# Self-attention's long units: two exponentials, the mask on VectorE, and the row maximum in two parts

## What was changed

For units with more than 512 scores in a row: TensorE no longer adds the mask, and it signals after the first 512 scores. VectorE takes the maximum of these 512, waits for the rest, adds the mask to the last 128 columns in PSUM, takes the maximum of the rest and then the minimum of the two negated maxima. ScalarE takes the exponential in two instructions, each with its own sum, and signals after the first; TensorE may transpose the first four blocks at that signal. The two sums are added before the reciprocal. Short units stay as they were.

```diff
+def long_units(n):
+    return sum(unit(m)[1] >= 4 for m in range(n))
...
+        esum_4 = at("esum_4", G2 + 4096, [P, 2, NBLK // 2])
+        nmx_2 = at("nmx_2", G2 + 4128, [P, 4])
...
                             dst = ps[:, 2 * (n % 2) + j // 4, 0:w]
-                            edge = j + 4 > i
+                            edge = j + 4 > i and i < 4
                             last = pe.matmul(dst, q[0:DQ, i * P:(i + 1) * P], k[0:DQ, j * P:j * P + w],
                                              start=True, stop=not edge)
+                            if i >= 4 and j == 0:
+                                last.then_inc(s_ps_4, 1)
                             if edge:
                                 last = pe.matmul(ps[:, 2 * (n % 2) + j // 4, w - P:w], ident_h[:, :], future[:, :],
                                                  start=False, stop=True)
...
                         i = unit(n)[1]
-                        pe.wait_ge(s_exp, here(s_exp, n + 1))
                         for part, j0 in enumerate(range(0, i + 1, 4)):
+                            if part == 0 and i >= 4:
+                                pe.wait_ge(s_exp_4, here(s_exp_4, long_units(n + 1)))
+                            else:
+                                pe.wait_ge(s_exp, here(s_exp, n + 1))
                             m = chunks_before(n) + part
                             if m >= 2:
                                 pe.wait_ge(pt_sb, here(pt_sb, m - 1))
...
                             act.wait_ge(pt_ps, here(pt_ps, chunks_before(n - 1)))
-                        act.activation(prob[:, n % 2, 0:w], banks(2 * (n % 2))[:, 0:w], ACT.Exp,
+                        first = 0
+                        if w > HT:
+                            first = HT
+                            act.activation(prob[:, n % 2, 0:HT], ps[:, 2 * (n % 2), :], ACT.Exp,
+                                           bias=stat(nmx, n), accum_out=stat(esum_4, n)).then_inc(s_exp_4, 1)
+                        act.activation(prob[:, n % 2, first:w], banks(2 * (n % 2))[:, first:w], ACT.Exp,
                                        bias=stat(nmx, n), accum_out=stat(esum, n)).then_inc(s_exp, 1)
...
                     def row_max(n):
+                        w = (unit(n)[1] + 1) * P
+                        scored = banks(2 * (n % 2))
+                        if w > HT:
+                            col = 2 * (n % 2)
+                            dve.wait_ge(s_ps_4, here(s_ps_4, long_units(n + 1)))
+                            dve.tensor_reduce(nmx_2[:, col:col + 1], scored[:, 0:HT], AX.X, ALU.max, negate=True)
+                            dve.wait_ge(s_ps, here(s_ps, n + 1))
+                            link(dve.tensor_tensor(scored[:, w - P:w], scored[:, w - P:w], future[:, :], ALU.add))
+                            link(dve.tensor_reduce(nmx_2[:, col + 1:col + 2], scored[:, HT:w], AX.X, ALU.max, negate=True))
+                            dve.tensor_tensor(stat(nmx, n), nmx_2[:, col:col + 1], nmx_2[:, col + 1:col + 2], ALU.min).then_inc(s_max, 1)
+                            return
                         dve.wait_ge(s_ps, here(s_ps, n + 1))
-                        w = (unit(n)[1] + 1) * P
-                        dve.tensor_reduce(stat(nmx, n), banks(2 * (n % 2))[:, 0:w], AX.X, ALU.max, negate=True).then_inc(s_max, 1)
+                        dve.tensor_reduce(stat(nmx, n), scored[:, 0:w], AX.X, ALU.max, negate=True).then_inc(s_max, 1)

                     def recip_sums(hf):
                         dve.wait_ge(s_exp, here(s_exp, 8 * hf + 8))
+                        if hf % 2:
+                            link(dve.tensor_tensor(esum[:, :, 4:NBLK], esum[:, :, 4:NBLK], esum_4[:, :, :], ALU.add))
                         dve.reciprocal(rinv[:, :, :], esum[:, :, 4 * (hf % 2):4 * (hf % 2) + 4]).then_inc(r_inv, 1)
```

More of the change, by code:

```diff
@@ L169 @@
              "t_ready1": 16, "mean_ps": 6, "gate_ps": 4, "dt_ps": 1, "first_qk_ps": 6, "v_ps": 8,
-             "s_ps": 64, "side_ps": 66, "pt_ps": 96, "o_ps": 16, "mix_col": 3, "x_done": 24, "xs_ps": 8,
+             "s_ps": 64, "s_ps_4": 32, "side_ps": 66, "pt_ps": 96, "o_ps": 16, "mix_col": 3, "x_done": 24, "xs_ps": 8,
              "xpt_ps": 8, "xo_ps": 16, "c21_ps": 1, "u_done": 256, "p_done": 105, "h_hi": 24, "sq_ready": 24,
              "softplus_a": 2, "norm_done": 3, "bc_done": 6, "act_done": 8, "gate_done": 4, "lru_a": 4, "first_qk_act": 8,
-             "k_rope": 2, "k_rope_1": 2, "v_done": 8, "s_exp": 64, "side_act": 42, "pt_sb": 96, "mix_hi": 6, "mix_ln": 1, "mix_gt": 4, "mix_rstd": 3, "mg_hi": 1,
+             "k_rope": 2, "k_rope_1": 2, "v_done": 8, "s_exp": 64, "s_exp_4": 32, "side_act": 42, "pt_sb": 96, "mix_hi": 6, "mix_ln": 1, "mix_gt": 4, "mix_rstd": 3, "mg_hi": 1,
              "xk_done": 8, "mv_done": 2, "xs_exp": 8, "xpt_sb": 8, "xo_hi": 16, "sum_y": 4, "sum_hi": 16, "hm_sq": 64,
@@ L376, in trunk @@
         s_ps, s_max, s_exp, pt_ps, pt_sb, o_ps = (sem(n) for n in ("s_ps", "s_max", "s_exp", "pt_ps", "pt_sb", "o_ps"))
+        s_exp_4, s_ps_4 = sem("s_exp_4"), sem("s_ps_4")
         r_inv, y_done, y_sq, y_acc = sem("r_inv"), sem("y_done"), sem("y_sq"), sem("y_acc")
```

## The program it belongs to

```python
def one_block(args):                  # 8 blocks of 128 queries
    qi, i = args
    sc = jnp.einsum('bqhd,bkhd->bhqk', qi, k).astype(jnp.float32) * scale
    qpos = i * Q_BLOCK + jnp.arange(Q_BLOCK)
    mask = kpos[None, :] <= qpos[:, None]
    sc = jnp.where(mask[None, None], sc, -jnp.inf)
    p = jax.nn.softmax(sc, axis=-1).astype(v.dtype)
    return jnp.einsum('bhqk,bkhd->bqhd', p, v)
```

## Baseline

| | |
|---|---|
| time, median of 3 runs | 2906.83 us (2905.71 to 2909.55) |
| profiled execution, own time | 2907.68 us |
| its span | 2905.5 us |
| TensorE matmul busy | 2851.7 us, 98% |
| VectorE busy | 1533.3 us, 53% |
| ScalarE busy | 860.8 us, 30% |
| GpSimd busy | 1555.7 us, 54% |
| mean granted TensorE clock | 0.998 of full speed |

### One profiled run, no edit

The page is one execution under the profiler, slowest core; times in us unless marked ns, Lnnn a source line. Parts: engine busy times, 40 slices in busy tenths (PEclk is TensorE's granted clock), DMA queues, the critical chain, the costliest instruction groups (busy, mean ns, idle before and its releaser), DMA issues.

```text
span 2905.5 us, 36839 instructions
## 1 busy us (share of the span) xinstructions
PE 2851.7 (98%) x13294; PEld 2224.1 (77%) x13294; DVE 1533.3 (53%) x1949; ACT 860.8 (30%) x1440; POOL 1555.7 (54%) x1153
## 2 busy tenths in 40 slices
PE   8999999999999999999999999999999999999998
PEld 6766668886878888888887666688878788888886
DVE  8585556014565445554685755650246555545555
ACT  3455553223321111110224655432324111101113
POOL 4333333441487777777644224334315877777776
PEclk9999999999999999999999999999999999999999
DMA  3100011220111111111111000113101111111112
GB/s 135 48 10 5 16 37 51 87 88 15 44 44 58 47 41 56 58 47 43 60 61 37 14 1 16 44 51 109 59 22 44 40 54 58 51 43 50 58 54 77
DMA packets 61423, 140.37 MB, mean 48 GB/s; under 512 B 9232, under 2 KB 11280, under 8 KB 60688
## 3 DMA queue, kind: packets, MB, share of 16 engines
q1 hardware_dynamic: 61328, 139.06, 14.2%
HBM read 134.58 MB, written 4.46 MB: 48 GB/s over the span
## 4 chain that ended last, share of the span: by engine, by line
PE 86%; DVE 6%; POOL 3%; ACT 2%; issue 2%; DMA 1%; SPq 0%; POOLq 0%; DVEq 0%; ACTq 0%
PE ps L1357 23%; PE ps L1341 19%; PE ps L845 17%; PE ps L1213 6%; PE ps L1067 4%; PE ps L1097 2%; PE ps L1269 2%; PE ps L1293 2%; PE ps L1083 2%; PE ps L1228 1%; PE ps L961 1%; PE ps L1244 1%; DVE xbc L1852 1%; PE ps L1163 1%; POOL ring L751 1%
## 5 line engine op out<-in xcount | busy, mean ns | idle before, releaser
L1357 PE MATMUL ps<-hm_h,ring 128*128 128x512 f32 x2048 | 640.8, 391 | 4.5 <-DVE hm_l L2171 4.4
L2179 DVE TENSOR_TENSOR x<-ps,x 128x512 f32<-128x512 f32 x512 | 352.3, 690 | 273.9 <-PE ps L1357 273.3
L748 POOL TENSOR_TENSOR ring<-raw,ones 128x512 fp32r<-128x512 f32 x334 | 349.9, 1048 | 260.6 <-PE ps L1357 204.3
L1357 PEld LDWEIGHTS ps<-hm_h,ring 128*128 128x128 f32 x2048 | 384.5, 188 | 96.9 <-issue 16.5
L751 POOL TENSOR_TENSOR ring<-raw,ring 128x512 fp32r<-128x512 f32 x334 | 433.1, 1297 | 26.1
L845 PE MATMUL ps<-hA,wsp 128*128 128x512 f32 x1920 | 443.2, 392 | 1.1 <-POOL wsp L603 1.0
L600 POOL TENSOR_TENSOR wsp<-raw,ones 128x1024 fp32r<-128x1024 f32 x63 | 124.4, 1974 | 566.7 <-PE ps L845 454.6
L845 PEld LDWEIGHTS ps<-hA,wsp 128*128 128x128 f32 x1920 | 360.4, 188 | 82.0 <-issue 6.3
L1357 PE MATMUL ps<-hm_l,ring 128*128 128x512 f32 x1024 | 398.9, 390 | 0.0
L1341 PE MATMUL ps<-hT,ring 128*128 128x512 f32 x1440 | 331.9, 390 | 0.9 <-POOL ring L751 0.7
L1341 PEld LDWEIGHTS ps<-hT,ring 128*128 128x128 f32 x1440 | 270.3, 188 | 57.6 <-POOL ring L751 1.7
(11 more groups left out here) (308 smaller groups left out, 3940.2 us busy)
## 6 DMA issues: line engine op xcount, KB each, us to landing
raw<-in_weight_tiles SPq DMA_DIRECT2D x248, 256.0 KB, 2.6
raw<-in_weight_tiles SPq DMA_DIRECT2D x108, 512.0 KB, 3.2
outT<-x SPq DMA_DIRECT2D x16, 256.0 KB, 2.2
x<-in_xT SPq DMA_DIRECT2D x3, 1024.0 KB, 10.2
wh<-in_head_weights SPq DMA_DIRECT2D x8, 256.0 KB, 2.7
raw_early<-in_weight_tiles SPq DMA_DIRECT2D x4, 512.0 KB, 3.7
mem_s<-in_memT SPq DMA_DIRECT2D x2, 1024.0 KB, 4.8
x<-in_xT SPq DMA_DIRECT2D x2, 512.0 KB, 5.3
```

What stands on the lines that cost most here:

```text
L748: pool.tensor_tensor(ring[:, slot, 0, :], blk(i), ones[:, 0:1].to_broadcast([P, HT]), ALU.mult).then_inc(op_ready[slot], 1)
L1357: last = pe.matmul(ps[:, bank, :], w[:, part, k, (m % 2) * P:(m % 2 + 1) * P], h[k][:, cols_of(half)], start=(k == 0 and part == 0 and h i ...
L2179: dve.tensor_tensor(xm, ps[:, bank, :], xm, ALU.add).then_inc(x_add, 1)
```

## Measured

The kernel now needs 1.3% more time.

The changed kernel takes 2944.11 us (median; 2943.48 to 2944.78), the kernel before 2906.36 us in the same runs: 37.7 us more, a ratio of 1.0127 with a 95% interval of 1.0115 to 1.0139. That is far outside the forecast range of 2900 to 2921 us. The profiled execution took 2944.78 us, its span 2942.4 us.

The account below looks back on a forecast made before the run. TensorE was taken as the bound, busy 49.00 of 50.00 us in a stretch of self-attention. Tight places losing 8 us and other long units winning 3.6 us gave +4.4 us on 2906.8: 2911 us, range 2900 to 2921.

Parts of the forecast that it names:

- 40 tight places: Five of eight long units in each of 8 head pairs, where TensorE already waits; each loses about 0.2 us net, 8 us.
- VectorE comes out even: VectorE's serial work behind the second scoring product takes about 1.1 us again, against 1.09 us for a whole maximum at 896.
- a small minimum: Joining the half maxima on VectorE, counted with mask (0.29 us) and the rest's maximum within about 1.1 us.
- About 1.1 us again: VectorE's mask, rest's maximum and small minimum behind the second scoring product; at 640 columns some 0.4 us later.
- The mask's gain: TensorE drops 64 mask products in the two layers at 0.13 us each, 8 us in all.
- 0.15 us in each of 24: The other three of eight long units in each of 8 head pairs win about 0.15 us each, 3.6 us.
- ScalarE's part: ScalarE's exponential pays its fixed cost of about 0.26 us twice, a loss in the tight places.
- early signal that buys almost nothing: ScalarE's signal after the first half's exponential, meant to let transposes start sooner, gains almost nothing.
- The named reason for the missing gain: Transposes also need the bank freed by copying the previous unit's first half, which ScalarE does only behind both exponentials.

## Looking back

### Why the prediction was wrong

The forecast was 2911 us, 4.4 us over before: 0.26 us lost on ScalarE in each of 40 tight places (10.4 us), 6.0 us of it won back by the mask products that TensorE no longer does, and nothing lost on VectorE.

The main cause of the 37.7 us is the small minimum on VectorE that joins the two halves' maxima. It has two inputs from SBUF, and all 22 of the 64 that began while GpSimd was in the middle of an operation waited until that operation ended. With the minimum written as a reduction over one input, and nothing else changed, the kernel took 2922.27 instead of 2944.11 us, 21.8 us less; the minimum's durations went from 158 to 2317 ns to a steady 154 to 156 ns. With such a two-input minimum put into the kernel before, and nothing of the change, the kernel took 16.8 us longer.

**The step that failed: "VectorE comes out even".** The prediction summed the serial part behind the scores as the mask (0.29 us), the maximum of the rest and "a small minimum", about 1.1 us as before. It priced the minimum by its size alone. At 160 ns that price was right for 42 of 64. The other 22 took 24.2 us more together. They hit the loop where it hurts: GpSimd works during the long units of each pair of heads (12 of the 22 met its additions for the attention, accumulating squares or rotating q), and a slow minimum delays ScalarE's exponential and what stands behind it. In one such place TensorE stood idle for 2.09 us. The trace before could have warned. VectorE's operation on cz and EA, two inputs in SBUF as well, ranged there from 681 to 1573 ns around a median of 694. One case from the timeline of the kernel before (start, duration):

```profile
1723.14 1.04 POOL L632 TENSOR_TENSOR aU_lo<-tri_le,att_l 128x512 fp32r<-128x512 f32 x1
...
1723.44 1.28 DVE L1977 TENSOR_TENSOR ce<-cz,EA 128x512 f32<-128x512 f32 x1
```

It began inside GpSimd's 1.04 us and took 1.28 us instead of 0.69.

Even without these waits VectorE's part does not come out even. From the end of a unit's last scoring product (with the mask product where there is one) to the end of its last operation for the maximum, median of the 16 long units of each width, in us; the ends of products are modelled:

| scores in the row | before | changed | changed, one-input minimum |
|---|---|---|---|
| 1024 | 1.26 | 1.26 | 1.25 |
| 896 | 1.13 | 2.18 | 1.12 |
| 768 | 1.05 | 3.20 | 1.75 |
| 640 | 0.87 | 1.91 | 1.65 |

"About 1.1 us again" holds for the two wide rows once the waits are gone. At 640 it is not 0.4 but 0.8 us later, and at 768, which the prediction did not set apart, 0.7. Summed over the 64 long units this stretch grew from 73.0 to 99.6 us with the one-input minimum, and to 135.3 with the two-input one.

The Trainium skill, on the page "SBUF — State Buffer", section "Who interferes with whom", says that a VectorE instruction with two SBUF inputs contends with a GpSimd instruction that reads SBUF, that whoever is first blocks the other for the whole instruction, and that one with at most one SBUF input outside the two-port modes does not contend. The traces agree: the 22 slow minima end within 0.02 us of GpSimd's operation; the mask's addition with an input in PSUM stayed at 282 to 300 ns in all 64, 30 of which began inside a GpSimd operation, and the one-input reduction at 154 to 156 ns, with 28 begun inside one.

**The mask's gain was too large.** The prediction took 0.13 us for a mask product, the distance of two starts, and so 8 us for 64. Its sum then counted 0.06 us in each of 40 units and 0.15 us in each of 24, which is more than its own price. The chain of work that ended last in the kernel before shows what the product adds when TensorE is the bound (start, us on the chain):

```profile
1719.44 0.06 PE ps L1070
```

At 0.06 us each, the 64 are worth 3.8 us, not 8 and not 6.0. An estimate from the profiled executions agrees: with the mask alone moved, TensorE's busy time was 6.9 us less (2844.8 instead of 2851.7), of which about 3.4 come from the clock, which stood at half for 6.8 us in the attention stages of the profiled execution before and never in those of this one. Against the gain stands VectorE's addition of 0.30 us, which the maximum must wait for. With the mask alone moved the kernel took 6.4 us longer (ratio 1.0027, 1.0015 to 1.0040); with mask and two-part maximum but a one-input minimum, and one exponential, 8.7 us longer. So the loop had less slack than the "even" account allowed. With the mask alone moved, TensorE's waits for copied probabilities in the second attention stage grew from 14 with 7.5 us to 17 with 10.5 us.

**ScalarE's part had the right sign and too high a price.** The prediction expected the second exponential to cost its fixed 0.26 us in each of 40 tight places, with an early signal that buys almost nothing: 10.4 us before any gain from the mask. The fixed cost was right: with the exponential in two alone, ScalarE's busy time grew from 860.8 to 877.3 us, 0.26 us for each of 64. But that kernel, with the mask products still on TensorE, took 3.2 us longer (ratio 1.0013, 1.0003 to 1.0023), a third of the price, or 0.08 us a place. The named reason for the missing gain, that the transposes still need the copy which ScalarE makes behind both exponentials, was not tried by itself; the run shows only that no gain came.

**The waits also cost clock.** TensorE's granted clock fell to half (1.2 of 2.4 GHz) more often in the changed kernel. Its mean was 0.994 or 0.995 in all four executions, 0.996 or 0.997 in the four with the one-input minimum, and 0.997 to 0.999 in those of the kernel before. Columns of these rows: stretch, its length, busy time of TensorE, of its weight loads, of VectorE, ScalarE and GpSimd, granted clock, and two of DMA. The kernel before, 1680 to 1700 us:

```profile
1680.00:1690.00 10.00, 9.25 (x82) 6.16 (x82) 3.17 (x12) 4.79 (x12) 0.72 (x1) 1.00 0.01 2
1690.00:1700.00 10.00, 10.00 (x56) 5.67 (x52) 4.55 (x8) 7.30 (x20) 5.49 (x4) 1.00 0.01 2
```

The changed kernel, the same 20 us:

```profile
1680.00:1690.00 10.00, 6.62 (x41) 3.88 (x39) 7.47 (x14) 4.28 (x14) 4.10 (x3) 0.92 0.01 2
1690.00:1700.00 10.00, 10.00 (x48) 6.42 (x49) 3.35 (x7) 5.29 (x15) 3.08 (x4) 0.74 0.00 0
```

In the first of these stretches TensorE was busy for 6.62 of 10 us and stood idle for 3.23 us in one piece, waiting for EL. The clock's mean was 0.92 there and 0.74 in the next. Summed over all ten-microsecond stretches of the two attention stages, about 24 us ran at half clock in the changed kernel's profiled execution, and about 7 in the one before and in the one with the one-input minimum. The extra 17 us cost at most half of that, 8.5 us (an estimate), and they belong to the 21.8 us of the minimum. The two profiled executions, 24.2 us apart, agree: with the one-input minimum TensorE's busy time was 8.3 us less for the same matmuls (2848.7 instead of 2857.0) and its idle time 15.9 us less (69.5 instead of 85.4). So about a third of the gain was clock and two thirds waiting, in one execution of each.

**The account.** 37.7 us: 21.8 from the two-input minimum (its waits and the clock they cost), 15.2 from the rest over the kernel before, and 0.8 by which the kernel before differed between the two sets of rounds (rounded). Of the 15.2, 8.7 us came with the mask and the two-part maximum alone and 3.2 with the exponential in two alone. The missing 3 us lie within the intervals of these runs or are the two delays together; that stays open. The exponential in two did cost more beside VectorE's part, 6.5 us with the one-input minimum and 9.1 with the two-input one, than the 3.2 us alone, but these intervals overlap too. In the prediction's own terms: ScalarE cost 3.2 us alone and not 10.4, the mask gave 3.8 and not 6.0, and VectorE, priced at nothing, cost 21.8 us by the minimum's waits and, as an estimate, 8.7 + 3.8 = 12.5 us by its longer serial part.

### What to carry to other kernels

Price a small VectorE operation by its operands, not only by its size: with two inputs in SBUF it can wait for all that is left of a GpSimd operation, and on a loop between engines that wait comes back as idle time of the bound engine. Look for it in the smallest, median and largest duration of like operations, before and after a change. Here a reduction over two neighbouring columns did the same work without the wait, and an addition with one operand in PSUM did not wait either. Moving a 0.06 us product off the busy engine did not pay here, because a 0.3 us operation took its place on the loop.

### What the runs showed of the hardware

A VectorE operation of one element in each partition and two inputs in SBUF took up to 2317 ns instead of 160 while GpSimd was at work, and ended within 0.02 us of GpSimd's operation in all 22 cases; the one-input form of the same minimum took 154 to 156 ns in all 64 places, 28 of them inside a GpSimd operation.

The granted clock fell in the changed kernel around such waits: a stretch of 10 us in which TensorE was busy for 6.62 us, with one idle time of 3.23 us, had a mean clock of 0.92 and the next one 0.74. Idle time in sum does not tell when. In the profiled executions TensorE was idle for about 22 us in the two attention stages of the kernel before, about 33 with the mask alone moved and about 35 with the mask, the two-part maximum and the one-input minimum; yet the clock fell in these stages in the first and not in the other two, whose mean over the span was 0.999. Executions of one kernel differ in this as well: the six with the mask alone moved had means from 0.996 to 0.999.
